# Three more gather slots, two fewer weight slots, and one ScalarE table set for Ln and Exp in a two-layer streaming trunk

## The chip, the core and the metric

The kernel runs on one core of a Trainium2 chip. The number is the time of one execution on the device in microseconds (us), the median of several runs of the same program. The core has TensorE (PE, matrix multiply), VectorE (DVE), ScalarE (ACT), GpSimd (POOL) and SyncE (SP). They run side by side and wait for each other by semaphores. Sixteen DMA engines move data between HBM and the on-chip memory SBUF; here GpSimd issues the gathers and SyncE issues the weight loads.

## What is computed

Two layers over two groups of tokens: one prompt of 256 frames and 8 running streams of 16 frames (128 tokens). Each layer is a mixer followed by a feed-forward part that looks up experts (PEER):

```python
h = rmsnorm(x, g_norm[l, 0]) * (1 + sc1) + sh1
z = h @ w_in[l]                       # split into pool, gMLP and attention parts
y = concat([pool_mix, gmlp_mix, diff_attn]) @ w_out[l]
x = x + gt1 * y
h2 = rmsnorm(x, g_norm[l, 1]) * (1 + sc2) + sh2
x = x + gt2 * peer_ffn(h2, w_pq[l], sub_keys[l], u_tab[l], v_tab[l])

def peer_ffn(...):
    # per token: 8 heads, top 16 of 128 x 2 keys, then top 16 of the sums: 128 experts
    a = einsum('tkd,td->tk', u_tab[ei], hx)   # 128 rows of u_tab per token
    w = gate * gelu(a)
    return einsum('tk,tkd->td', w, v_tab[ei]) # 128 rows of v_tab per token
```

The shifts, scales and gates (sh, sc, gt) come from a conditioning vector through a Silu and the matrices w_ada. For 384 tokens and two layers the feed-forward part reads 768 x 128 rows of each table, 4 KB a row.

## The kernel before

**Units and tiles.** There are four units, numbered n: layer 0 streams (unit 0), layer 0 prompt (1), layer 1 streams (2) and layer 1 prompt (3). A unit's dense part is `front(n)`: norm, projection (18 chunks of w_in), pool and gMLP maps, attention, w_out (8 chunks), second norm, then 16 chunks of w_pq with the keys and VectorE's top-k (`topk`, `experts`). Tokens are worked in tiles of 128: units 0 and 2 have one, units 1 and 3 two, six in all.

**Gathers.** For each tile GpSimd issues 128 gathers from u_tab and 128 from v_tab; one gather fetches 128 rows of 4 KB into one slot of a ring with `NR = 15` slots. VectorE forms the dot of a u slot with the tokens (L783) and frees the slot; TensorE takes v slots four at a time (`batch`, L1240) through the matrix Wd that ScalarE fills with the weights. `ORDER` fixes the order of all 1536 gathers by hand: u rows of a later tile alternate with v rows of an earlier one. Gather p uses slot p % NR and waits until gather p - NR has been consumed.

**Order.** Every engine runs its own program in order. `SPAN` and `COST` spread the steps of a front over the gathers of earlier tiles: at each step `tick` first consumes the gathers that are due, then does the step. A front on VectorE, TensorE and ScalarE thus holds up the gathers behind it, and the other way round. Front 0 has no gathers beside it, but 42 of the 48 loads of w_ada, 1 MB each, from GpSimd's queue, which have to be used before the first gather.

**Weights.** SyncE loads every chunk in the order of use (`load_w`, L365) into a ring of `NWR = 6` slots of 4.6 KB in each partition. A chunk waits for the chunk that had its slot: `used` names the semaphore, for w_pq the scores of that chunk (`sc_pe`), which TensorE works out one chunk later.

**ScalarE.** Copies out of PSUM, squares, Exp, and the reciprocal square root as Ln (L451) and Exp with scale -0.5 (L452). A function needs the table set that holds it; the compiler puts in a load where the set changes. Silu is used once (L455), Gelu once a tile (L501).

**Buffers.** A tile's output is copied out of PSUM into `ysb` (1024 numbers in each partition), turned by TensorE and added to x by VectorE (`outputs`, `turn_outputs`, `y_residual`). The same room holds `mpart`, a scratch of the modulation at the start. `hg[g]` is the normalised input of group g, 1024 numbers in each partition for the streams, 2048 for the prompt.

Of the kernel before, what the change touches and what calls it, by code (L numbers as in the profile page):

```python
# [11 lines left out]
ALU = mybir.AluOpType  # L12
# [3 lines left out]
DEPTH, D, P = 2, 1024, 128  # L16
SEQ, NB, NS, PAST = 256, 8, 16, 128
T = SEQ + NB * NS
KD = D // P
# [3 lines left out]
NMOD = 6  # L23
# [9 lines left out]
UNITS = 2 * DEPTH  # L33
WIDE = (P, SEQ)
NT = tuple(WIDE[n % 2] // P for n in range(UNITS))
T0 = tuple(sum(NT[:n]) for n in range(UNITS + 1))
# [25 lines left out]
    for _kind, _i in unit_chunks(_n):  # L62
        W_AT[_n, _kind, _i] = len(W_AT)
WSLOT = KD * P + NKEY
NWR = 6
MAPS = H * P + 2 * 64


# [7 lines left out]
OUTS = tuple(4 * n for n in range(UNITS + 1))  # L76


NR = 15
QUAD = 32  # L80

NFULL = 4 * 16
# [33 lines left out]
RES_OF = {t: p for p, t in RES_AT.items()}  # L116


T_NORM, T_Z, T_MAPS, T_LG, T_TURN, T_ONORM, T_OUT, T_NORM2, T_PQ, T_EXP = 0, 1, 19, 20, 22, 24, 26, 34, 35, 51
COST = [8] + [4] * ZN + [5] + [8, 8, 10, 10, 20, 6] + [4] * KD + [8] + [5] * (2 * PH) + [6] * 16  # L120

# [36 lines left out]
def build(nc, a, o):  # L158

    ctx = ExitStack()  # L160
    with ctx:
        here = [(nc.sbuf_base + 63) // 64 * 64]

        def at(name, shape, off, dt=F32):
            return nc.alloc_sbuf_tensor_at(name, [P] + shape, dt, offset=off)

        def room(size):
            here[0] += (size + 31) // 32 * 32
            return here[0] - (size + 31) // 32 * 32

        def own(name, shape, dt=F32):
            return at(name, shape, room(int(np.prod(shape)) * (2 if dt == BF16 else 4)), dt)
# [4 lines left out]
        hg = [own(f"h{g}", [KD, WIDE[g]]) for g in range(2)]  # L177
# [11 lines left out]
        gate = [own(f"gate{s}", [P]) for s in range(3)]  # L189
        eF = own("eF", [P])  # L190
        cT = own("cT", [KD, 32])
        YS = room(D * 4)
        ysb = at("ysb", [D], YS)
        wring = [own(f"wring{s}", [WSLOT]) for s in range(NWR)]
        G0 = room(NR * D * 4)
        ring = [at(f"ring{s}", [D], G0 + s * D * 4) for s in range(NR)]
        WD = room(P * QUAD * 4)
# [59 lines left out]
        oneh = at("oneh", [DIST], G0 + 19456)  # L257
        line = at("line", [DIST], G0 + 21504)
        relb = at("relb", [H], G0 + 23552)
        mpart = [at(f"mpart{s}", [512], YS + s * 2048) for s in range(2)]  # L260

        assert here[0] <= nc.sbuf_usable_end, (here[0], nc.sbuf_usable_end)
        ps = ctx.enter_context(nc.psum_tensor("ps", [P, 8, 512], F32))
        line_d = nc.dram_tensor("bias_line", (H, DIST), F32, kind="Internal").ap()

        def sem(name):
            return ctx.enter_context(nc.semaphore(name))

        def sems(name, n):
            return [sem(f"{name}{s}") for s in range(n)]  # L270

        ld_first, ld_const, ld_x, ld_hist, ld_bias, st_line, st_out = (sem(n) for n in ("ld_first", "ld_const", "ld_x", "ld_hist", "ld_bias", "st_line", "st_out"))
        ld_ada, ld_adp, ld_w, ld_r = sems("ld_ada", ADA_SP), sems("ld_adp", ADA_BUF), sems("ld_w", NWR), sems("ld_r", NR)
        silu_done, adm_pe, adm_ev, ada_tr, mods_done = (sem(n) for n in ("silu_done", "adm_pe", "adm_ev", "ada_tr", "mods_done"))
# [19 lines left out]
        htok_pe, u_dot, gelu_done, w_done, w_pe, wd_zero, wd_done = (  # L294
            sem(n) for n in ("htok_pe", "u_dot", "gelu_done", "w_done", "w_pe", "wd_zero", "wd_done"))
        v_pe, y_ev, y_pe, y_add = sem("v_pe"), sem("y_ev"), sem("y_pe"), sem("y_add")
# [18 lines left out]
        def chunk(n, kind, i):  # L315
            return wring[W_AT[n, kind, i] % NWR]

        def loaded(eng, n, kind, i):
            w = W_AT[n, kind, i]
            eng.wait_ge(ld_w[w % NWR], 16 * (w // NWR + 1))  # L320

# [15 lines left out]
        def _(sp):  # L337
# [20 lines left out]
            def load_w(n, kind, i):  # L358
                w = W_AT[n, kind, i]
                if w >= NWR:  # L360
                    used(sp, *every[w - NWR])
                dst = chunk(n, kind, i)
# [34 lines left out]
        @block.gpsimd  # L397
        def _(g):
            g.memset(brev[0][:, :, P:2 * P], NEG).then_inc(bias_init, 1)

            def toeplitz(k, q0, nq, k0, nk, first):

                src = bass.AP(line_d.tensor, DIST // 2 + first - (nq - 1), [[1, nq], [DIST, H], [1, nk]])
                g.dma_start(brev[k][q0:q0 + nq, :, k0:k0 + nk], src).then_inc(ld_bias, 16)

            def bias_windows():

                g.wait_ge(st_line, 16)
                g.wait_ge(bias_init, 1)
                toeplitz(1, 0, P, 0, P, 0)  # L410
                toeplitz(2, 0, P, 0, 2 * P, -P)
                for b in range(NB):
                    toeplitz(0, NS * b, NS, 0, PAST, -PAST)
                    toeplitz(0, NS * b, NS, PAST + NS * b, NS, 0)

            for x in range(ADA_SP, ADA_N):
                if x == KD:
                    bias_windows()
                if x >= ADA_BUF:
                    g.wait_ge(adm_pe, ADA_PREV[x] + 1)  # L420
                g.dma_start(wada[ADA_SLOT[x]][:], a["wada"][x // KD, x % KD]).then_inc(ld_adp[ADA_SLOT[x]], 16)  # L421
            g.wait_ge(flip_pe, 6)
            g.wait_ge(adm_pe, ADA_N)
            for p, (kind, n) in enumerate(ORDER):
                t, i = n // P, n % P
                if p >= NR:
                    before, m = ORDER[p - NR]
                    if before == "u":
                        g.wait_ge(u_dot, m + 1)
                    else:  # L430
                        g.wait_ge(v_pe, m // 4 + 1)
                if kind == "u":
                    if i * PARTS_OF[t] % P == 0:
                        g.wait_ge(eu_done, EP0[t] + i * PARTS_OF[t] // P + 1)
                    g.indirect_dma_start(ring[p % NR][:], None, a["u"], bass.IndirectOffsetOnAxis(ap=eU[t % 3][:, i:i + 1], axis=0)).then_inc(ld_r[p % NR], 16)  # L435
                else:
                    if i == 0:
                        g.wait_ge(ev_done, t + 1)
                    tok = QUAD * (i % 4) + i // 4
                    g.indirect_dma_start(ring[p % NR][:], None, a["v"], bass.IndirectOffsetOnAxis(ap=eV[t % 3][:, tok:tok + 1], axis=0)).then_inc(ld_r[p % NR], 16)  # L440

        @block.scalar
        def _(act):
            step = counted(act)

            def copy(dst, src, **k):
                return act.activation(dst, src, ACT.Copy, **k)  # L447
# [5 lines left out]

            act.wait_ge(ld_first, 16 * 4)
            act.activation(cT[:], cT[:], ACT.Silu).then_inc(silu_done, 1)  # L455
            act.wait_ge(line_pe, 1)
            step(copy(line[0:H, :], ps[0:H, 7, :]), line_ev)
            act.dma_start(line_d, line[0:H, :]).then_inc(st_line, 16)
# [40 lines left out]
            def gelu(t):  # L499
                act.wait_ge(u_dot, (t + 1) * P)  # L500
                act.activation(adot[t % 3][:], adot[t % 3][:], ACT.Gelu).then_inc(gelu_done, 1)  # L501

            def diagonals(t):

# [7 lines left out]
            def outputs(t):  # L512

                act.wait_ge(v_pe, NBATCH * (t + 1))
                if t:
                    act.wait_ge(y_add, t)
                copy(ysb[:], ps[:, 2:4, :].rearrange("p b d -> p (b d)")).then_inc(y_ev, 1)

            def root(n, w):
                act.wait_ge(ss_pe, 2 * n + w + 1)  # L520
# [196 lines left out]
        def _(dve):  # L717
            step = counted(dve)
            chain = dve_chain
            tt, ts, stt, red = nc.vector.tensor_tensor, nc.vector.tensor_scalar, nc.vector.scalar_tensor_tensor, nc.vector.tensor_reduce  # L720
# [70 lines left out]
            def y_residual(t):  # L791

                dve.wait_ge(y_pe, t + 1)
                m = mods[t // 3]
                row = 5 * KD
                x = xg[int(t % 3 > 0)]
                if t % 3:
                    cols = slice((t % 3 - 1) * P, (t % 3) * P)
                    for k in range(KD):
                        src = ps[:, 2 + k // 4, k % 4 * P:(k % 4 + 1) * P]  # L800
                        ins = stt(x[:, k, cols], src, m[:, row + k, 0:1], x[:, k, cols], ALU.mult, ALU.add)  # L801
                    step(ins, y_add)
                    return
                y = ysb[:].rearrange("p (k b s) -> p k b s", k=KD, b=NB)
                src = ps[:, 2:4, :].rearrange("p v (k b s) -> p (v k) b s", k=4, b=NB)
                step(tt(y, src, m[:, row:row + KD, 1:C9].unsqueeze(3).broadcast_to([P, KD, NB, NS]), ALU.mult), chain)
                step(tt(x[:].rearrange("p k n -> p (k n)"), x[:].rearrange("p k n -> p (k n)"), ysb[:], ALU.add), y_add)

            def spread(m, g, row, k0, k1):

# [13 lines left out]
            def front(n):  # L824
# [158 lines left out]
                tick(n, T_NORM2)  # L983
                norm(1)
                sc, _, sv, si = picking(n)

                def topk(u):
# [132 lines left out]
        def _(pe):  # L1120
            mm = nc.tensor.matmul
            idn = cst[:, C_ID:C_ID + P]
# [121 lines left out]
            def turn_outputs(t):  # L1244

                pe.wait_ge(y_ev, t + 1)
                for k in range(KD):
                    ins = nc.tensor.transpose(ps[:, 2 + k // 4, k % 4 * P:(k % 4 + 1) * P], ysb[:, k * P:(k + 1) * P], idn)  # L1248
                ins.then_inc(y_pe, 1)

            def front(n):
# [330 lines left out]
```

## Time and profile before

| | |
|---|---|
| median of three runs | 2464.87 us (2464.08 to 2469.27) |
| the profiled execution | 2461.61 us, span of its records 2459.6 us |
| VectorE, GpSimd, TensorE, ScalarE busy | 56%, 61%, 52%, 12% of the span |
| moved by DMA | 969.15 MB, mean 394 GB/s |
| share of the gathers' queue | 87.5% of the DMA engines' time |
| chain that ended last | DMA 29%, VectorE 27%, TensorE 24%, GpSimd 11% |

The span is the time from the first to the last instruction of the profiled execution; the run took 2.0 us more than it. The chain is followed back from the last instruction: at each step to what released it. Stretches are given in microseconds from the span's start. A row of idle time names the engine and line that ended it.

### The profile page before, as it was taken

Reading aid. Unit: us, or ns where it says so; the run is one execution under the profiler, and the core shown is the slowest. Engines: PE = TensorE matmul, PEld = TensorE weight load, DVE = VectorE, ACT = ScalarE, POOL = GpSimd, SP = SyncE. Lnnn points to the kernel's source line nnn. Section 1 sums busy time; section 2 is a strip of 40 time slices with the busy share of each in tenths; the row PEclk is TensorE's granted clock in tenths of the full one; section 3 lists DMA queues with packets and bytes.
Section 4 is the critical chain, followed back from the end, with each engine's and each line's share of the span. In section 5 each row is a group of like instructions: output and inputs, shape, how many; then the busy total and the mean of one; then the engine's idle time right before and its main releaser. Section 6 shows DMA issues by size and latency. Waiting matters only on the chain.

```text
span 2459.6 us, 21881 instructions
## 1 busy us (share of the span) xinstructions
PE 1269.5 (52%) x7582; PEld 712.8 (29%) x7582; DVE 1372.2 (56%) x3238; ACT 284.7 (12%) x620; POOL 1492.9 (61%) x1601
## 2 busy tenths in 40 slices
PE   5978756795300356465655385599500023333554
PEld 2657645551000333133321075466100000000111
DVE  1327999645599845445250479725499964443000
ACT  1222422110000111001000042221000000000000
POOL 2112556566776665666567665555777677777774
PEclk8989878897655677577778587799755556666887
DMA  9999899999999999999999999989999999999998
GB/s 378 390 417 334 328 399 389 409 408 398 409 409 378 374 408 409 409 410 409 401 409 409 409 409 402 380 341 389 379 410 409 350 410 409 409 409 409 409 409 333
DMA packets 260005, 969.15 MB, mean 394 GB/s; under 512 B 29780, under 2 KB 30804, under 8 KB 253496
## 3 DMA queue, kind: packets, MB, share of 16 engines
q0 software_dynamic: 227968, 850.53, 87.5%
q1 hardware_dynamic: 31920, 117.22, 12.3%
q8 instruction: 61, 1.00, 0.2%
q14 instruction: 48, 0.39, 0.0%
q10 hardware_dynamic: 8, 0.01, 0.0%
HBM read 962.38 MB, written 5.27 MB: 393 GB/s over the span
## 4 chain that ended last, share of the span: by engine, by line
DMA 29%; DVE 27%; PE 24%; POOL 11%; issue 6%; ACT 2%; SPq 0%; POOLq 0%; DVEq 0%; ACTq 0%
DVE ring L783 19%; DMA ring<-in_u,eU 14%; DMA ring<-in_v,eV 12%; POOL ring L440 9%; PE ps L1240 7%; PE ps L1451 6%; PE ps L1283 3%; POOL ring L435 3%; PE ps L1423 2%; PE ps L1141 1%; DMA wada<-in_wada 1%; DMA wring<-in_wpq 1%; DMA wring<-in_win 1%; PE ps L1440 1%; PE ps L1287 1%
## 5 line engine op out<-in xcount | busy, mean ns | idle before, releaser
L783 DVE CUSTOM_DVE_ANT_0 ring<-ring,ps 128x1024 f32<-128x1024 f32 x768 | 902.6, 1218 | 461.6 <-DMA ring<-in_u,eU 329.8
L435 POOL DMA_INDIRECT ring<-in_u,eU x768 | 729.3, 950 | 428.6 <-issue 164.9
L440 POOL DMA_INDIRECT ring<-in_v,eV x768 | 730.8, 952 | 338.6 <-issue 190.5
L1240 PE MATMUL ps<-ring,Wd 128*32 128x512 f32 x3072 | 535.6, 833 | 606.6 <-DMA ring<-in_v,eV 599.4
L1240 PEld LDWEIGHTS ps<-ring,Wd 128*32 128x32 f32 x3072 | 112.9, 135 | 955.9 <-issue 951.3
L1451 PE MATMUL ps<-h,wring 128*128 128x128 f32 (+1 forms) x1024 | 196.5, 349 | 23.6 <-ACT h L529 20.6
L1451 PEld LDWEIGHTS ps<-h,wring 128*128 128x128 f32 x1024 | 165.5, 204 | 82.4 <-issue 59.0
L1283 PE MATMUL ps<-h,wring 128*128 128x128 f32 (+1 forms) x768 | 145.8, 352 | 31.3 <-DVE h L847 13.5
L1283 PEld LDWEIGHTS ps<-h,wring 128*128 128x128 f32 x768 | 129.0, 210 | 54.4 <-issue 42.3
L1216 PE MATMUL ps<-cst,eF 128*128 128x128 f32 x6 | 2.6, 426 | 272.4 <-DVE eU L1104 272.4
L992 DVE MAX8 sv<-sc 128x8 f32<-128x128 f32 x160 | 40.6, 287 | 174.9 <-ACT sc L447 173.1
L421 POOL DMA_DIRECT2D wada<-in_wada x42 | 22.4, 535 | 174.3 <-PE ps L1141 174.3
L801 DVE SCALAR_TENSOR_TENSOR x<-ps,mods,x 128x128 f32<-128x128 f32 x32 | 8.6, 343 | 189.5 <-PE ps L1248 189.5
L1423 PE MATMUL ps<-h,wring 128*128 128x128 f32 (+1 forms) x512 | 99.9, 355 | 16.0 <-ACT rs L451 12.1
L1423 PEld LDWEIGHTS ps<-h,wring 128*128 128x128 f32 x512 | 84.9, 208 | 45.3 <-ACT rs L451 14.6
L1216 PEld LDWEIGHTS ps<-cst,eF 128*128 128x128 f32 x6 | 1.0, 168 | 277.5 <-DVE eU L1104 275.0
L1287 PEld LDWEIGHTS ps<-wring,h 128*128 128x128 f32 x576 | 67.7, 196 | 12.2 <-issue 8.3
L1287 PE MATMUL ps<-wring,h 128*128 128x128 f32 x576 | 69.0, 280 | 3.4 <-ACT vtok L447 3.4
L783 DVE DVE_READ_ACCUMULATOR2_ANT adot<- 128x1 f32 x768 | 63.2, 82 | 0.0
L1141 PE MATMUL ps<-wada,cT 128*32 128x512 f32 x384 | 56.1, 678 | 13.0 <-DMA wada<-in_wada 13.0
L447 ACT ACTIVATE ysb<-ps 128x1024 f32<-128x1024 f32 x6 | 6.1, 1024 | 388.4 <-PE ps L1240 388.4
L447 ACT ACTIVATE q<-ps 128x256 f32<-128x256 f32 (+1 forms) x48 | 16.7, 349 | 266.6 <-PE ps L1451 266.6
(206 smaller groups left out, 1094.8 us busy)
## 6 DMA issues: line engine op xcount, KB each, us to landing
wada<-in_wada POOLq DMA_DIRECT2D x42, 1024.0 KB, 12.1
wring<-in_win SPq DMA_DIRECT2D x72, 512.0 KB, 7.4
wring<-in_wpq SPq DMA_DIRECT2D x64, 576.0 KB, 7.3
wring<-in_wout SPq DMA_DIRECT2D x32, 512.0 KB, 7.5
ring<-in_u,eU POOLq DMA_INDIRECT x768, 8.6
ring<-in_v,eV POOLq DMA_INDIRECT x768, 9.2
wada<-in_wada SPq DMA_DIRECT2D x6, 1024.0 KB, 13.6
wring<-in_ckT SPq DMA_DIRECT2D x8, 512.0 KB, 6.9
```

The source lines that it names most:

```text
L435: g.indirect_dma_start(ring[p % NR][:], None, a["u"], bass.IndirectOffsetOnAxis(ap=eU[t % 3][:, i:i + 1], axis=0)).then_inc(ld_r[p % NR], 16)
L440: g.indirect_dma_start(ring[p % NR][:], None, a["v"], bass.IndirectOffsetOnAxis(ap=eV[t % 3][:, tok:tok + 1], axis=0)).then_inc(ld_r[p % N ...
L447: return act.activation(dst, src, ACT.Copy, **k)
L783: nc.vector.tensor_tensor_reduce(ring[p % NR][:], ring[p % NR][:], ps[:, 0:2, :].rearrange("p b d -> p (b d)"), 1.0, 0.0, ALU.mult, ALU.ad ...
L992: ins = nc.vector.max(sv[i][:, u, k], sc[i][:, u, :])
L1141: ins = mm(ps[32 * q:32 * q + 32, 2 + m % 2, :], cT[:, k, :], wada[ADA_SLOT[x]][:, q * 512:(q + 1) * 512], start=(k == 0), stop=(k == KD - ...
L1240: ins = mm(ps[QUAD * q:QUAD * q + QUAD, 2 + half, :], Wd[:, QUAD * q + c, :], ring[at4[q] % NR][:, half * 512:(half + 1) * 512], start=(c ...
L1283: ins = mm(ps[:, 4 + u % 2, 0:N], weight("z", u, k), h[:, k, :], start=(k == 0), stop=(k == KD - 1))
L1287: ins = mm(ps[:, 4 + u % 2, i * P:(i + 1) * P], h[:, k, i * P:(i + 1) * P], weight("z", u, k), start=(k == 0), stop=(k == KD - 1))
L1423: ins = mm(ps[:, 4 + c % 2, 0:N], weight("out", c, k), h[:, k, :], start=(k == 0), stop=(k == KD - 1))
L1440: ins = mm(ps[:, 6, i * P:(i + 1) * P], q2[u % 2][n == 0][:, i * P:(i + 1) * P], keys_, start=True, stop=True)
L1451: ins = mm(ps[:, 4 + u % 2, 0:N], weight("pq", u, k), h[:, k, :], start=(k == 0), stop=(k == KD - 1))
```

## The change

- The ring of gather slots grows from 15 to 18, the ring of weight slots shrinks from 6 to 4. One weight slot is 4608 bytes in each partition, one gather slot 4096.
- `ysb` has no room of its own any more. A tile's output is copied into `hg[0]` for the two tiles of the streams and into the first half of `hg[1]` for the four of the prompt, and turned from there. For the first tile of a prompt ScalarE also waits until the second tile's tokens have been turned (`htok_pe`), as they are read from the same buffer.
- `mpart` moves into gather slot 15. GpSimd waits with the gather into that slot until all twelve modulation rows are written (`mods_done`).
- ScalarE loads the set `natural_log_exp_and_others` by name behind Silu and behind the Gelus of tiles 0 to 3. No other load is left but those of Silu and Gelu.

```diff
-NWR = 6
+NWR = 4
...
-NR = 15
+NR = 18
...
+LOG_EXP = "natural_log_exp_and_others"
...
-        YS = room(D * 4)
-        ysb = at("ysb", [D], YS)
...
-        mpart = [at(f"mpart{s}", [512], YS + s * 2048) for s in range(2)]
+        mpart = [at(f"mpart{s}", [512], G0 + 61440 + s * 2048) for s in range(2)]
+        ysb = [hg[g][:].rearrange("p k n -> p (k n)")[:, 0:D] for g in range(2)]
...
             for p, (kind, n) in enumerate(ORDER):
                 t, i = n // P, n % P
+                if p == 15:
+                    g.wait_ge(mods_done, DEPTH * NMOD)
...
             act.activation(cT[:], cT[:], ACT.Silu).then_inc(silu_done, 1)
+            act.preload_act_table_set(LOG_EXP)
...
                 act.activation(adot[t % 3][:], adot[t % 3][:], ACT.Gelu).then_inc(gelu_done, 1)
+                if t < T0[UNITS - 1]:
+                    act.preload_act_table_set(LOG_EXP)
...
-                copy(ysb[:], ps[:, 2:4, :].rearrange("p b d -> p (b d)")).then_inc(y_ev, 1)
+                if t % 3 == 1:
+                    act.wait_ge(htok_pe, t + 2)
+                copy(ysb[int(t % 3 > 0)], ps[:, 2:4, :].rearrange("p b d -> p (b d)")).then_inc(y_ev, 1)
```

ScalarE, front 3, a normalisation of the queries and keys in the projection. `qkT` holds them, `rs` the reciprocal roots. Before:

```order
L582 ACTIVATE sq_115<-qkT_105 128x512 [waits z_ev]
L447 ACTIVATE qkT_105<-ps 128x256 [waits z_pe]
L451 ACT_TABLE_LOAD
L451 ACTIVATE rs<-ps,cst 128x512 [waits qkss]
L452 ACT_TABLE_LOAD
L452 ACTIVATE rs<-rs 128x512 [waits qkms]
L447 ACTIVATE qkT_105<-ps 128x256 [waits z_pe]
L582 ACTIVATE sq_115<-qkT_105 128x512 [waits z_ev]
```

In the changed kernel:

```order
L589 ACTIVATE sq_115<-qkT_105 128x512 [waits z_ev]
L449 ACTIVATE qkT_105<-ps 128x256 [waits z_pe]
L453 ACTIVATE rs<-ps,cst 128x512 [waits qkss]
L454 ACTIVATE rs<-rs 128x512 [waits qkms]
L449 ACTIVATE qkT_105<-ps 128x256 [waits z_pe]
L589 ACTIVATE sq_115<-qkT_105 128x512 [waits z_ev]
```

The two loads ahead of Ln and Exp are gone; so it is at each of the reciprocal roots, and of 68 loads in the program 11 are left.

GpSimd, the gathers of the first tile around the end of the ring; `u_dot` counts VectorE's dots. Before:

```order
L435 DMA ring12_100<-in_u,eU0_67 128x1024
L435 DMA ring13_101<-in_u,eU0_67 128x1024
L435 DMA ring14_102<-in_u,eU0_67 128x1024
L435 DMA ring0_88<-in_u,eU0_67 128x1024 [waits u_dot]
L435 DMA ring1_89<-in_u,eU0_67 128x1024 [waits u_dot]
L435 DMA ring2_90<-in_u,eU0_67 128x1024 [waits u_dot]
L435 DMA ring3_91<-in_u,eU0_67 128x1024 [waits u_dot]
```

In the changed kernel:

```order
L437 DMA ring12_97<-in_u,eU0_67 128x1024
L437 DMA ring13_98<-in_u,eU0_67 128x1024
L437 DMA ring14_99<-in_u,eU0_67 128x1024
L437 DMA ring15_100<-in_u,eU0_67 128x1024 [waits mods_done]
L437 DMA ring16_101<-in_u,eU0_67 128x1024
L437 DMA ring17_102<-in_u,eU0_67 128x1024
L437 DMA ring0_85<-in_u,eU0_67 128x1024 [waits u_dot]
L437 DMA ring1_86<-in_u,eU0_67 128x1024 [waits u_dot]
L437 DMA ring2_87<-in_u,eU0_67 128x1024 [waits u_dot]
```

The wait for the first dot moves three gathers back, and a wait for the modulation rows stands at the sixteenth gather.

SyncE, the first chunks of w_pq in front 0; `wo_pe` counts chunks of w_out used, `sc_pe` scores done. Before:

```order
L388 DMA x1_53<-in_x1 128x2048
L365 DMA wring5_87<-in_wpq 128x1152 [waits wo_pe]
L365 DMA wring0_82<-in_wpq 128x1152 [waits wo_pe]
L365 DMA wring1_83<-in_wpq 128x1152 [waits wo_pe]
L365 DMA wring2_84<-in_wpq 128x1152 [waits wo_pe]
L365 DMA wring3_85<-in_wpq 128x1152 [waits wo_pe]
L365 DMA wring4_86<-in_wpq 128x1152 [waits wo_pe]
L365 DMA wring5_87<-in_wpq 128x1152 [waits sc_pe]
L365 DMA wring0_82<-in_wpq 128x1152 [waits sc_pe]
```

In the changed kernel:

```order
L388 DMA x1_53<-in_x1 128x2048
L365 DMA wring3_84<-in_wpq 128x1152 [waits wo_pe]
L365 DMA wring0_81<-in_wpq 128x1152 [waits wo_pe]
L365 DMA wring1_82<-in_wpq 128x1152 [waits wo_pe]
L365 DMA wring2_83<-in_wpq 128x1152 [waits wo_pe]
L365 DMA wring3_84<-in_wpq 128x1152 [waits sc_pe]
L365 DMA wring0_81<-in_wpq 128x1152 [waits sc_pe]
```

The fifth chunk of w_pq, not the seventh, is the first to wait for the scores of another chunk of w_pq.

## Rows read from the trace of the kernel before

**Rows 1.** The page: DMA busy tenths and rate in 40 equal slices.

```profile
DMA  9999899999999999999999999989999999999998
GB/s 378 390 417 334 328 399 389 409 408 398 409 409 378 374 408 409 409 410 409 401 409 409 409 409 402 380 341 389 379 410 409 350 410 409 409 409 409 409 409 333
```

**Rows 2.** Stretches: length; PE, PEld, DVE, ACT, POOL busy (count); PEclk; DMA share; GB/s.

```profile
224.00:280.00 56.00, 40.23 (x171) 33.22 (x163) 45.42 (x143) 18.92 (x32) 26.85 (x28) 0.90 0.80 297
350.00:410.00 60.00, 34.66 (x130) 26.86 (x131) 57.98 (x114) 16.57 (x35) 35.62 (x38) 0.69 1.00 377
780.00:865.00 85.00, 25.68 (x162) 21.52 (x162) 72.73 (x123) 8.95 (x18) 52.94 (x55) 0.63 0.95 360
1520.00:1765.00 245.00, 177.69 (x966) 111.59 (x967) 138.49 (x474) 44.20 (x118) 141.34 (x147) 0.83 0.97 371
1900.00:1955.00 55.00, 0.47 (x1) 0.18 (x1) 54.28 (x94) 1.87 (x3) 33.07 (x34) 0.50 0.91 342
1955.00:2440.00 485.00, 193.57 (x1008) 42.40 (x1010) 167.25 (x284) 2.45 (x5) 355.51 (x380) 0.69 1.03 409
```

**Rows 3.** Waits of GpSimd for slots: us in total, times, longest.

```profile
POOL ring L435 <- DVE adot L783: 157.5, 177, 19.8
...
POOL ring L440 <- PE ps L1240: 115.5, 67, 8.9
```

**Rows 4.** ScalarE by line: busy us, mean ns, idle before, releaser.

```profile
L451 ACT ACT_TABLE_LOAD x30 | 38.5, 1283 | 17.8 <-DVE qkT L877 10.7 <-DVE h L968 6.6
L452 ACT ACT_TABLE_LOAD x30 | 38.5, 1283 | 0.5
```

**Rows 5.** The chain of waits, 161 to 263 us: start, length, what.

```profile
161.40 24.42 DMA wring<-in_wpq
...
193.09 1.79 PE ps L1451 x16
...
195.10 1.79 PE ps L1451 x16
...
230.67 1.28 ACT L452
...
246.37 0.24 DVE mods L738
...
262.80 1.22 DVE ring L783
```

**Rows 6.** The chain of waits, 1399 to 1743 us: start, length, what.

```profile
1399.10 7.71 DMA ring<-in_v,eV
...
1424.20 1.28 ACT L452
...
1473.47 1.28 ACT L451
...
1475.47 1.28 ACT L452
...
1568.36 1.28 ACT L451
...
1620.08 1.28 ACT L452
...
1633.76 3.65 PE ps L1451 x16
...
1639.71 3.65 PE ps L1451 x16
...
1742.36 6.84 DMA ring<-in_v,eV
```

**Rows 7.** Weight loads of the stretch 1640 to 1692 us, issue to landing.

```profile
DMA to landing us min/median/max: 6.8/7.9/8.4
```

**Rows 8.** Weight loads of the stretch 186 to 208 us, issue to landing.

```profile
DMA to landing us min/median/max: 4.7/4.9/11.3
```

**Rows 9.** Weight loads of the stretch 400 to 412 us, issue to landing.

```profile
DMA to landing us min/median/max: 13.6/13.9/14.1
```

More of the change, by code:

```diff
@@ L803, in y_residual @@
                     return
-                y = ysb[:].rearrange("p (k b s) -> p k b s", k=KD, b=NB)
+                y = ysb[0].rearrange("p (k b s) -> p k b s", k=KD, b=NB)
                 src = ps[:, 2:4, :].rearrange("p v (k b s) -> p (v k) b s", k=4, b=NB)
                 step(tt(y, src, m[:, row:row + KD, 1:C9].unsqueeze(3).broadcast_to([P, KD, NB, NS]), ALU.mult), chain)
-                step(tt(x[:].rearrange("p k n -> p (k n)"), x[:].rearrange("p k n -> p (k n)"), ysb[:], ALU.add), y_add)
+                step(tt(x[:].rearrange("p k n -> p (k n)"), x[:].rearrange("p k n -> p (k n)"), ysb[0], ALU.add), y_add)
             def spread(m, g, row, k0, k1):
@@ L1247, in turn_outputs @@
                 for k in range(KD):
-                    ins = nc.tensor.transpose(ps[:, 2 + k // 4, k % 4 * P:(k % 4 + 1) * P], ysb[:, k * P:(k + 1) * P], idn)
+                    ins = nc.tensor.transpose(ps[:, 2 + k // 4, k % 4 * P:(k % 4 + 1) * P], ysb[int(t % 3 > 0)][:, k * P:(k + 1) * P], idn)
                 ins.then_inc(y_pe, 1)
```

## The prediction, made before the changed kernel ran

> **What bounds the kernel now.** I read the page's forty slices first: the DMA line stands at 8 or 9 in every slice, while its GB/s line stands near 409 and falls to 328 in some of them [rows 1]. So the kernel is paced by bytes: between 1955 and 2440 us it moves 409 GB/s and nothing else matters there [rows 2]. One gather is 128 rows of 4 KB, 0.524 MB, so 1.28 us at that rate. The second view gives the rate by stretch, and what a stretch lost is its length times (1 - rate/409): 224 to 280 lost 15.3 us, 350 to 410 4.7, 780 to 865 10.2, 1520 to 1765 22.8 and 1900 to 1955 9.0 [rows 2]. Only these losses, some smaller ones, the start and the tail can be won; the bytes stay.
>
> The third view says why the rate falls: GpSimd, which issues the gathers, waits for VectorE's dot to free a slot (157.5 us in 177 waits, the longest 19.8) or for TensorE's batch to do so (115.5 us in 67) [rows 3]. In the lulls all 15 slots hold rows that have landed while VectorE or TensorE is busy with a layer's front. The last view is the chain of waits: between its DMA steps at 1399.10 and 1742.36 it holds no DMA step, but matmuls, VectorE work and ScalarE table loads [rows 6]. I call a piece between two waits for a landing a computing stretch.
>
> **Three more gather slots.** Within a computing stretch consumers never wait for data, so its length is set by compute; at its end GpSimd is as far ahead as the ring allows, 18 rows in place of 15. The DMA then has three gathers less to move before the next wait: 3 x 1.28 = 3.84 us, once per computing stretch however many lulls lie in it, and never more than the stretch lost. The five stretches named lose more than that, so 5 x 3.84 = 19.2 us. Bounds: 0, if something else stops GpSimd; in a stretch with two or three lulls another 3.84 for each after the first, if consumers catch up with the DMA in between. VectorE is busy 72.7 of 85 us at 780 to 865 and 54.3 of 55 at 1900 to 1955 [rows 2], so I see little catching up and take one each.
>
> **Two weight slots fewer.** 1.05 MB less lies ahead, 2.56 us of DMA. In steady work this costs no bytes: the weights are two chunks less ahead at the start of a stretch and at its end. The price is latency. A w_pq chunk's slot comes free with its scores, one chunk later, so with four slots a load has two periods before TensorE needs it. In the 256-token fronts the period is 1639.71 - 1633.76 = 5.95 us, so 11.9 us [rows 6], and weights landed in 6.8 to 8.4 us there [rows 7]: hidden, with 3.5 us to spare. A projection chunk has three periods of 3.65 us, 10.95: hidden too. In the first front the period is 195.10 - 193.09 = 2.01 us, so two are 4.0, and a load takes 4.9 [rows 5, 8]. Three chunks then need 4.9 + 2.0 = 6.9 us instead of 6.0, about 0.3 us a chunk over some six, until the products of the modulation weights lengthen the period: 2 us. Ahead of that the chain waits 24.42 us for a w_pq chunk behind modulation weights [rows 5]; a request two chunks later there, and the cache chunks that fill all four slots, cost 0 to 7 us more, since the queue is full of data that is needed anyway. I take 2 for that, nearer the low end because the data ahead of it has to come whatever the order. Sum for the first front: +4, bounds 0 and 9.
>
> **ScalarE's tables.** Each square root is a Ln and an Exp, and each had its own load: 30 and 30 of 1283 ns [rows 4]. In the order of the changed kernel 11 loads are left, of 68. So ScalarE is spared 57 x 1.283 = 73 us, but it is idle most of the span, and only loads on the chain in a computing stretch count. In the long one five stand there, at 1424.20, 1473.47, 1475.47, 1568.36 and 1620.08 [rows 6]: 6.4 us. Bounds 0 (VectorE or TensorE is late next) and 6.4; I take 6.4, as each stands between two engines that wait for it and the stretch has 22.8 us of lost DMA time to take it up. One at 230.67, ahead of the first dot, counts 1.28 [rows 5]. Loads before 161 go into the 24.42 us wait. In 350 to 410 the slots alone nearly use up the loss, so nothing more there. The four new loads behind Gelu come while VectorE multiplies by the gate and TensorE turns the weights; without that cover each would cost 1.28.
>
> The trace also answers what a load costs beyond itself: from the one at 1473.47 to the next at 1475.47 lie 2.00 us, so 0.72 is left for the Ln of 128x512 between them and for anything that the load leaves behind [rows 6]. The Trainium skill, "ScalarE: Activation LUTs", What ACT_TABLE_LOAD costs, adds a drain of some 1.38 us to the load, 2.66 us for a switch. By that price the five would give an estimated 13.3 us; 0.72 us has no room for such a drain, so the measured price stands.
>
> **Small edits, at nothing.** The copies of a tile's output, the transposes and the residual keep their shape and only change buffer. For the second tile ScalarE also waits until the third tile's tokens are turned, which happened some hundred rows earlier; behind it on ScalarE is the copy that TensorE's transposes want, so a real wait would show there. The gather into slot 15 waits for the last modulation row, since a scratch buffer lies in that slot. That write ends at 246.6 [rows 5], and the first dot is at 262.80: before, this gather waited for the first dot. Behind it on GpSimd are only gathers.
>
> **The sum.** The first stretch: -3.84 - 1.28 + 4 = -1.1. 350 to 410, 780 to 865, 1900 to 1955: -3.84 each, -11.5. The long one: -3.84 - 6.4 = -10.2. Together -22.9 us. The profiled execution took 2461.6 us (span 2459.6 and 2.0 around it), which becomes 2438.7; against the median of 2464.87 the forecast is 2442.0.
>
> **Rivals.** (1) The lulls pay more than once. Where a stretch has two or three lulls and consumers reach the DMA's front in between, the ring refills and each lull gains: at most one more at 780, two more in the long stretch and one more at 1900, 15.4 us, so 2427 (and 2424 if the first front loses little). For it: GpSimd stalls several times in each. Against it: VectorE's busy shares. 0.13.
>
> (2) The weights' lead is paid in every stretch: if the two chunks missing had to be fetched in each of the five, 5 x 2.56 = 12.8 us of the gain goes, 2455. Against it: the lead is the same at both ends. 0.12.
>
> (3) Nothing to measure: as (2), and the table loads uncover a path equally long (VectorE is near full in parts of the long stretch), 6.4 us less: 2461. 0.06.
>
> (4) Slower: the weight queue chokes in the two 256-token fronts. Where gathers restart in a burst a weight load took 13.6 to 14.1 us [rows 9]. If more gathers in flight made 14 us usual, w_pq would run at (14 + 5.95)/3 = 6.65 us a chunk, +0.70 for 16, and the projection at (14 + 3.65)/4 = 4.41, +0.76 for 18: 25 us a front, 50 in two, less 22.9: 2492. It begins at a landing time of 10.95 us, in the projection, and has eaten the whole gain at 12.6. Against it: weights landed within 8.4 us although up to 15 gathers were queued [rows 7]. 0.05. By the Trainium skill, "DMA: Bandwidth & Descriptors", Queues, rings and completion order, an engine takes packets from its queue rows in turn, so more gathers in their own row should not hold up the weights' row; the landing times agree with that.
>
> **How the numbers follow.** The forecast has 0.64: 2442, by its bounds 2434 (no loss in the first front) to 2453 (9 us there and half the table gain). Rivals 0.13, 0.12, 0.06 and 0.05. The range 2427 to 2456 takes in (1) and (2) and leaves out (3) and (4) and some of the edges. A measurement of this kernel can tell about 0.2%, 4.9 us, from no change. Faster: 0.64 + 0.13 and nearly all of (2), 0.88. Same: 0.07, slower: 0.05.
>
> **What would show it.** Right: at 350 to 410 the rate close to 409; GpSimd's waits for slots down by some 20 us in total; the chain between the two DMA steps some 6 us shorter; the first dot some 2.7 us later than 262.80, with 18 gathers issued ahead of it. Wrong: weights landing later than 9 us in the 256-token fronts, TensorE waiting for them, or lulls unchanged with GpSimd waiting for something that is not a slot.

## The result, and the profile after

The changed kernel takes 2453.72 us, the median of 6 runs (2449.58 to 2455.24), beside 2464.47 us for the kernel before on the same chip. The ratio is 0.9957 with a 95% interval of 0.9945 to 0.9969: 10.75 us faster, where 22.9 us were forecast. The time lies inside the range, but the gain is under half of the forecast. The profiled execution took 2454.19 us (span 2452.3).

The page after, DMA busy tenths and rate in 40 slices (before: [rows 1]); the fourth slice, 184 to 245 us, fell from 334 to 290 GB/s:

```profile
DMA  9998999999999999999999999999999999999998
GB/s 379 369 380 290 358 408 398 410 409 409 409 409 405 372 390 408 409 410 409 409 409 409 409 409 409 386 358 409 377 410 409 374 410 409 409 409 409 409 409 333
```

Two stretches of [rows 2] after (columns as there), and one more, 117 to 131 us:

```profile
117.00:131.00 14.00, 14.00 (x115) 5.80 (x107) 3.13 (x4) 0.60 (x1) 1.06 (x2) 0.50 1.01 399
...
350.00:410.00 60.00, 32.13 (x114) 24.33 (x115) 57.79 (x112) 13.57 (x43) 33.19 (x36) 0.62 1.02 400
...
1900.00:1955.00 55.00, 0.47 (x1) 0.18 (x1) 54.28 (x94) 1.87 (x3) 35.86 (x36) 0.50 0.95 369
```

The same early stretch in the kernel before:

```profile
117.00:131.00 14.00, 7.22 (x79) 3.48 (x72) 7.44 (x16) 4.04 (x16) 2.11 (x4) 0.81 1.02 419
```

In the lulls the rate rose as expected: 377 to 400 GB/s at 350 to 410, 342 to 369 at 1900 to 1955. But TensorE is busy in all of the 14.0 us at 117 to 131, at a granted clock of 0.50, where it was busy for 7.2 at 0.81.

GpSimd's waits for slots after (us, times, longest; before: [rows 3] and two smaller rows below):

```profile
POOL ring L442 <- PE ps L1247: 197.0, 110, 8.5
...
POOL ring L437 <- DVE adot L790: 148.3, 220, 14.0
...
POOL ring L442 <- DVE adot L790: 16.9, 21, 5.8
...
POOL ring L437 <- PE ps L1247: 2.4, 4, 0.6
```

And before:

```profile
POOL ring L435 <- PE ps L1240: 90.2, 55, 8.4
...
POOL ring L440 <- DVE adot L783: 32.7, 83, 4.1
```

Together 395.9 us before and 364.6 after: 31 us less waiting for VectorE and TensorE to free a slot. The longest wait for VectorE is 14.0 us, not 19.8. ScalarE's table loads after (before: 60 on two lines, [rows 4], and 8 more):

```profile
L504 ACT ACT_TABLE_LOAD x5 | 6.4, 1283 | 0.1
...
L506 ACT ACT_TABLE_LOAD x4 | 5.1, 1283 | 0.1
```

With one each at Silu and behind it, eleven loads are left. The chain of waits from 105 to 276 us (start, length, what; before: [rows 5]):

```profile
107.38 9.33 DMA wring<-in_ckT
...
116.75 1.08 PE ps L1357 x16
...
129.22 0.70 DVE lg L955
...
171.17 20.36 DMA wring<-in_wpq
...
206.09 5.86 DMA wring<-in_wpq
...
217.57 9.89 DMA wring<-in_wpq
...
274.22 1.22 DVE ring L790
```

The first dot comes at 274.22 us, not at 262.80: 11.4 us late, where 2.7 were forecast. The chain holds three waits for w_pq chunks where it had one, and a new wait of 9.33 us, from issue to landing, for a cache-key chunk (`in_ckT`, stored keys that the attention's logits read). TensorE's timeline around that wait (start, busy us, line, what, idle before and what ended it):

```profile
111.09 1.07 PE L1148 MATMUL ps<-wada,cT 128*32 128x512 f32 x8
112.09 0.64 PE L1357 MATMUL ps<-wring,qpad 64*32 64x128 f32 x16
...
116.75 1.08 PE L1357 MATMUL ps<-wring,qpad 64*32 64x128 f32 x16 [3.60 <-DMA wring<-in_ckT]
...
128.39 0.79 PE L1359 MATMUL ps<-qkT 64*128 64x128 f32 x2
```

The same part of the logits in the kernel before:

```profile
112.77 0.64 PE L1350 MATMUL ps<-wring,qpad 64*32 64x128 f32 x16
...
119.28 0.49 PE L1352 MATMUL ps<-qkT 64*128 64x128 f32 x2
```

The same 16 matmuls of L1357 take 0.64 us before the 3.60 us of idle time and 1.08 after it. The chain from 1390 to 1800 us (before: [rows 6], with no DMA step between 1399 and 1742):

```profile
1397.08 11.45 DMA ring<-in_v,eV
...
1452.40 26.09 DMA ring<-in_u,eU
...
1488.41 26.82 DMA ring<-in_u,eU
```

Where the kernel before had a piece of some 335 us without a wait for a landing, the changed one waits for a gather at 1452 and again at 1488: the chain has met the DMA.

Where the time went is read best from when each gather is used up. The first column is the place in the order of gathers, the second the time in the kernel before, then the change in the changed kernel:

```
first u row      264.0  +11.4
gather   96      409.8   +8.4
gather  144      486.6   +3.5
gather  384      819.9   +5.0
gather  456      925.5   +3.6
gather  768     1390.1   +1.7
gather  816     1457.1   -3.8
gather  864     1539.6   +2.1
gather  960     1707.0   +0.2
gather 1056     1831.5   -3.8
gather 1200     2018.1   -7.1
last v row      2450.8   -7.3
```

It loses 11.4 us before the first gather is used and then wins it back in steps of 3 to 5 us at the lulls. Around 1457 it is 5.5 us better for a moment and has lost that again by 1540.

### The profile page after: what moved, and what is told of

Read it like the earlier page. It is cut to its first block, busy times and chain, and to the rows that moved or that the text cites. A ratio compares the mean times of both kernels' runs of the same rounds, so it can differ in the third digit from the quotient of the medians.

```text
span 2452.3 us, 21824 instructions
## 1 busy us (share of the span) xinstructions
PE 1271.5 (52%) x7582; PEld 712.2 (29%) x7582; DVE 1371.2 (56%) x3238; ACT 211.7 (9%) x563; POOL 1494.5 (61%) x1601
## 4 chain that ended last, share of the span: by engine, by line
DMA 31%; DVE 27%; PE 19%; POOL 13%; issue 7%; ACT 1%; SPq 1%; POOLq 0%; DVEq 0%; ACTq 0%
DVE ring L790 19%; DMA ring<-in_v,eV 17%; DMA ring<-in_u,eU 11%; POOL ring L442 10%; PE ps L1247 7%; PE ps L1458 5%; POOL ring L437 4%; DMA wring<-in_win 2%; PE ps L1430 2%; PE ps L1290 1%; DMA wring<-in_wpq 1%; PE ps L1148 1%; DVE pick L1105 1%; DVE eq L1103 1%; PE ps L1264 1%
## 5 line engine op out<-in xcount | busy, mean ns | idle before, releaser
L1290 PE MATMUL ps<-h,wring 128*128 128x128 f32 (+1 forms) x768 | 145.9, 353 | 28.3 <-DVE h L854 11.5
L1002 DVE FIND_INDEX8 si<-sv,sc 128x8 uint32<-128x128 f32 x160 | 44.0, 285 | 0.0
## 6 DMA issues: line engine op xcount, KB each, us to landing
wada<-in_wada POOLq DMA_DIRECT2D x42, 1024.0 KB, 10.8
```

Of the source, the lines that this page charges most:

```text
L1002: ins = nc.vector.max_index(si[i][:, u, k], sv[i][:, u, k], sc[i][:, u, :])
L1290: ins = mm(ps[:, 4 + u % 2, 0:N], weight("z", u, k), h[:, k, :], start=(k == 0), stop=(k == KD - 1))
```

## The experiments

Medians of 4 to 12 runs each; the ratios are to runs of the kernel before on the same chip (2463.56 us for the first four experiments, 2464.68 for the last four). A ratio of 0.001 is 2.46 us. The first dot is from the profiled execution, one of each kernel.

```
kernel          row slots  weight slots      loads  median us  ratio [95% interval]      first dot
before          15         6                 68     2464.47    1                         262.80
changed         18         4                 11     2453.72    0.9957 [0.9945, 0.9969]   274.22
e1_tables       15         6                 11     2463.02    0.9994 [0.9985, 1.0003]   264.22
e2_nwr4         15         4                 68     2475.45    1.0044 [1.0029, 1.0058]   273.84
e5_nr15         15         4                 11     2470.52    1.0024 [1.0015, 1.0034]   275.51
e4_six_first    18         6, then 4         11     2445.02    0.9922 [0.9907, 0.9937]   264.67
e7_maps         18         4, maps apart     11     2448.51    0.9941 [0.9927, 0.9954]   268.74
e9_six_pq       18         4, 6 for w_pq 0   11     2451.88    0.9949 [0.9935, 0.9962]   271.03
e3_no_tables    18         4                 68     2457.53    0.9973 [0.9963, 0.9982]   272.55
e8_more_tables  18         4                 131    2499.58    1.0147 [1.0131, 1.0162]   293.02
```

In the expectations "my theory" is the one formed from the two traces: the weight slots cost far more in the first front than forecast, the row slots pay as forecast, the table loads give little. The rival is the prediction's own sum.

### One part alone: the table loads

```diff
 (the kernel before)
             act.activation(cT[:], cT[:], ACT.Silu).then_inc(silu_done, 1)
+            act.preload_act_table_set(LOG_EXP)
...
                 act.activation(adot[t % 3][:], adot[t % 3][:], ACT.Gelu).then_inc(gelu_done, 1)
+                if t < T0[UNITS - 1]:
+                    act.preload_act_table_set(LOG_EXP)
```

> The kernel before with one part of the change alone: the log-exp table set loaded by name behind Silu and four Gelus; 15 row slots and 6 weight slots stay. The prediction's sum gives this part -6.4 (five loads in the long computing stretch) and -1.28 (one load ahead of the first dot): 2464.5 - 7.7 = 2457. My theory after the result: the loads near 1424 to 1476 lie in time in which the DMA queues were full, the one at 1568 beside VectorE's dots, so what they give is waited for again; only the first front and scraps are left, -1 to -3: 2461.5 to 2463.5. Its trace should then hold some 11 table loads, and in the chain between 1400 and 1743 waits for gathers (some 26 us) that the kernel before does not have there.

Measured: 0.9994 [0.9985, 1.0003], a gain of 1.5 us that may be none. 7.7 us lies outside the interval (its end is 3.7). So 57 loads fewer, 73 us of ScalarE's time, are worth next to nothing here. Between 1410 and 1530 its chain now holds a wait for a gather of 22.91 us at 1494.33, where the chain before held none. Its first dot is at 264.22, 1.4 us later than before and not 1.28 earlier: the load ahead of it is gone from the chain, but in this execution TensorE starts the w_pq chunks at 183.47, and before it started them at 179.64. So a difference of a microsecond or two between two first dots is not to be read closely.

### One part alone: the weight slots

```diff
 (the kernel before)
-NWR = 6
+NWR = 4
```

> The kernel before with 4 weight slots in place of 6 and nothing else. The prediction's sum gives this +4 (bounds 0 to 9): 2468.5. My theory after the result: some 12 us in the first front alone (the first dot late by as much), of it some 9 in front of the w_pq chunks, where the cache chunks fill all four slots, TensorE waits for one of them and its granted clock falls to half, and some 3.7 in the w_pq chunks, which then come one after the other; nothing later gives it back, since gathers pace the rest: 2476 (2473 to 2479). The first dot should stand at some 274 us in place of 262.8, and TensorE's granted clock near 0.5 around 117 to 131 us.

Measured: 1.0044 [1.0029, 1.0058], 10.8 us slower; the first dot at 273.84. The early stretch shows the same half clock as in the changed kernel:

```profile
117.00:131.00 14.00, 13.94 (x114) 6.00 (x114) 2.81 (x4) 0.60 (x1) 1.05 (x2) 0.50 0.99 390
```

So nearly all of the first front's loss comes from the weight slots alone: 11.0 us of the first dot in this kernel, 11.4 in the changed one. The prediction took 4, with bounds 0 and 9; the measured value lies above both, and its interval, 7.1 to 14.3 us, leaves out the 4 but not the 9.

### Taking back the row slots

```diff
 (the changed kernel)
-NR = 18
+NR = 15
+        MP = room(D * 4)
...
-        mpart = [at(f"mpart{s}", [512], G0 + 61440 + s * 2048) for s in range(2)]
+        mpart = [at(f"mpart{s}", [512], MP + s * 2048) for s in range(2)]
```

> The changed kernel with 15 row slots in place of 18; 4 weight slots and the named table loads stay. The prediction gives three slots 5 x 3.84 = 19.2, so by it this kernel takes 19.2 longer than the changed one: 2473. If the slots paid less (in the changed kernel's gain of 10.75 the weights cost no more than the forecast 4 and the tables give 7.7, which leaves 7 for the slots), it takes 2461. My theory: the slots paid as forecast, 2472 to 2474, with the DMA rate at 350 to 410 us back from about 400 to about 377 GB/s.

Measured: 1.0024 [1.0015, 1.0034], 16.5 us longer than the changed kernel by the ratios (0.0067), give or take some 4. Two stretches of [rows 2] in it:

```profile
350.00:410.00 60.00, 30.22 (x105) 22.45 (x104) 57.47 (x113) 13.15 (x42) 32.88 (x35) 0.57 1.00 386
1900.00:1955.00 55.00, 0.47 (x1) 0.18 (x1) 54.28 (x94) 1.87 (x3) 33.08 (x34) 0.50 0.94 356
```

At 1900 to 1955 the rate is 356 where 18 slots have 369, and at 350 to 410 it is 386 and not 400 (377 was expected: the weights' delay moves the stretch). In the changed kernel a gather is used earlier than in this one by 1.3 us at the first, 3.6 at gather 96, 6.6 at 144, 11.5 at 432, 10.1 at 960, 12.6 at 1056, 12.8 at 1152 and 16.6 at 1200. So the slots pay in steps of some 2 to 4 us, where 3.84 was forecast for each stretch; the long stretch gave 1 to 2.5, as one counts from gather 432 or 960 to 1056.

### Giving the first front its slots back

```diff
 (the changed kernel)
+W_FIRST = [4, 5]
...
+    return w < W_AT[0, "pq", 15]
...
+        wring += [at(f"wfirst{s}", [WSLOT], off) for s, off in enumerate((G0 + 65536, HG[1],))]
```

Each chunk gets the slot used longest ago, of six up to w_pq chunk 14 of unit 0, of four behind it; slot 4 lies in the room of row slots 16 and 17, which no gather needs so early, slot 5 in the prompt's idle `hg[1]`.

> The changed kernel, with six weight slots while the first layer's front runs: the two more lie in room that is idle until its last w_pq chunk has been used (row slots 16 and 17, which no gather needs yet, and the idle group's buffer of normalized tokens); from then on four. By my theory the first front's loss of some 12 us goes but for the last w_pq chunk: first dot at 262 to 265 us in place of 274, and the end some 10 us earlier than in the changed kernel: 2443 (2441 to 2446). By the prediction's sum only some 4 is to be had: 2450. If the early gain is swallowed by the DMA queues, which have the same bytes to move: 2453, with the first dot early and the end not.

Measured: 0.9922 [0.9907, 0.9937], 2445.02 us, 8.6 us faster than the changed kernel and 19.2 faster than the one before; the two intervals do not meet. Its stretches at 117 and 1900 us, and its chain ahead of the first dot:

```profile
117.00:131.00 14.00, 7.26 (x78) 3.96 (x75) 6.92 (x15) 4.04 (x16) 2.12 (x4) 0.86 1.02 417
...
1900.00:1955.00 55.00, 2.44 (x9) 1.75 (x9) 52.63 (x90) 1.87 (x3) 38.60 (x40) 0.50 0.97 380
```

```profile
151.67 30.61 DMA wfirst<-in_wpq
...
264.67 1.22 DVE ring L815
```

TensorE is busy 7.26 us again at a clock of 0.86, the chain has one wait for a w_pq chunk as in [rows 5], and the first dot is at 264.67. The early gain reaches the end: it is not waited away in the queues. This version beats both kernels.

### Which part of the first front: the cache-key chunks

```diff
 (the changed kernel)
+W_FIRST = [4]
+ALONE = (W_AT[0, "maps", 0],)
```

Slot 4, in row slot 16's room, takes the first unit's maps chunk and nothing else.

> The changed kernel, with a fifth weight slot for one chunk only: the first layer's maps chunk lies in a room of its own (row slot 16's place, which no gather needs yet), so that the four cache-key chunks cycle over the four slots without waiting for the maps. All else, the w_pq chunks too, has four slots. My theory: the wait for the fourth cache-key chunk (9.3 us in the chain at 107.4) is what the first front loses most by, since TensorE also falls to half its clock behind it; without it the logits end near 120 us in place of 129, the first dot stands some 9 us earlier (265), and the end comes to 2446 (2444 to 2449). Rival: the w_pq chunks wait in full DMA queues anyway (for 20.4 us before the first of them), so an earlier start of the logits is waited away there, and only their cadence counts: first dot at 272 to 274 us, time 2453.

Measured: 0.9941 [0.9927, 0.9954], 2448.51; the first dot at 268.74, between what the two theories gave. The clock in the early stretch is back:

```profile
117.00:131.00 14.00, 7.23 (x78) 4.11 (x75) 6.92 (x15) 4.05 (x17) 2.11 (x4) 0.81 1.01 416
```

but the chain has a new wait, for a cache-value chunk, and still three for w_pq:

```profile
120.49 18.77 DMA wring<-in_cv
...
166.20 19.90 DMA wring<-in_wpq
...
196.09 4.94 DMA wring<-in_wpq
...
211.85 10.06 DMA wring<-in_wpq
```

The logits are done near 120 us, as before the change, and the value chunk is then 18.77 us from its issue to its landing. So 5.5 us of the first dot hang on the cache-key wait, not 9: the value chunks and the w_pq chunks take the rest. The time, 3.9 us less by the ratios, give or take some 4.5, can't be told from the changed kernel's; the first dot and the clock can.

### Which part of the first front: the w_pq chunks

```diff
 (the changed kernel)
+W_FIRST = [4, 5]
...
+    return W_AT[0, "pq", 0] <= w < W_AT[0, "pq", 15]
```

> The counterpart: the changed kernel with six weight slots for the first layer's w_pq chunks 0 to 14 alone; the maps, the cache chunks and the output chunks have four. My theory: only the cadence of the w_pq chunks is mended, which in the changed kernel added some 3.7 us to a delay of 9: first dot at 270.5 us (269 to 272) and 2450 (2448 to 2452). Rival (the cadence counts and the logits' delay is waited away): first dot near 264, time 2443 to 2445.

Measured: 0.9949 [0.9935, 0.9962], 2451.88, with the first dot at 271.03, 3.2 us earlier than in the changed kernel. The time alone can't be told from the changed kernel's; the first dot and the chain can: one wait for w_pq is left, and the one for the cache keys stands.

```profile
106.88 10.10 DMA wring<-in_ckT
...
170.02 25.30 DMA wring<-in_wpq
...
271.03 1.22 DVE ring L815
```

5.5 and 3.2 us make 8.7, and both together (the six slots of the first front) gave 9.55. So, by these first dots, the loss of the first front is about two parts of cache chunks to one of w_pq cadence; the smaller part is only about twice the 1.4 us by which the first dot of e1 differs from that of the kernel before.

### The table loads taken back, and more of them

```diff
 (the changed kernel)
             act.activation(cT[:], cT[:], ACT.Silu).then_inc(silu_done, 1)
-            act.preload_act_table_set(LOG_EXP)
...
                 act.activation(adot[t % 3][:], adot[t % 3][:], ACT.Gelu).then_inc(gelu_done, 1)
-                if t < T0[UNITS - 1]:
-                    act.preload_act_table_set(LOG_EXP)
```

> The changed kernel without the loads by name, so that each square root's Ln and Exp has a load of its own again (68 loads in place of 11); 18 row slots and 4 weight slots stay. By the prediction's sum 7.7 us are lost: 2461. My theory, by the run with the table loads alone, which gained 1.4 us (an interval from -0.7 to 3.7): 2453.7 to 2456.

Measured: 0.9973 [0.9963, 0.9982], 3.9 us longer than the changed kernel by the ratios, give or take some 4: between the two theories, with both just inside the uncertainty. A third pair has the same difference: the kernel with 15 row slots and named loads (e5) is 4.9 us shorter by the ratios than the one with four weight slots alone (e2), give or take some 4, small edits included. With the 1.5 us of the first table run, whose interval is the narrowest, the loads are worth some 2 to 3 us; 7.7 is ruled out in the kernel before, and only just reached or allowed by the two pairs with four weight slots. The trace tells where they go; its execution, 2454.45 us, is one of the fastest of ten, so the 3.9 us itself is not in it. Its chain holds the loads of the long stretch again:

```profile
1424.74 1.28 ACT L454
...
1473.59 1.28 ACT L453
...
1475.59 1.28 ACT L454
...
1490.53 25.61 DMA ring<-in_u,eU
```

Gather 816 is used 4.0 us later than in the changed kernel, gather 864 only 0.9 later; gather 960 is 2.6 later, and gather 1032 0.3. At 1490.53 the chain waits for a gather whose landing, 1490.53 + 25.61 = 1516.1, is within 1 us of the changed kernel's, 1488.41 + 26.82 = 1515.2. The loads are on the chain, and still, in these two executions, nothing is won by taking them away.

```diff
 (the changed kernel, in rsqrt)
+                act.preload_act_table_set("gelu_and_others")
+                act.preload_act_table_set(LOG_EXP)
                 step(act.activation(dst, src, ACT.Ln, ...), taken)
+                act.preload_act_table_set("gelu_and_others")
+                act.preload_act_table_set(LOG_EXP)
                 return act.activation(dst, dst, ACT.Exp, scale=-0.5)
```

> The changed kernel with loads added: ahead of each Ln and of each Exp of a square root ScalarE loads Gelu's table set and then the log-exp set again, 131 loads in all in place of 11 (the kernel before had 68). By the prediction's prices (5 loads in the long stretch and one ahead of the first dot, 1.28 us each, twice over): 15.4 us more, 2469. My theory: time in which the DMA queues are full takes up the delay; only the first front, where the w_pq chunks or the first dot wait for ScalarE, pays: 2455 to 2460.

Measured: 1.0147 [1.0131, 1.0162], 2499.58: both theories missed. From 11 to 68 loads the kernel loses some 2 to 3 us; from 68 to 131 it loses some 43 (the ratios differ by 0.0174), over half of what the 63 loads take (63 x 1.283 = 81 us). The chain of the first front shows why, around the root at 68 us:

```profile
68.37 1.28 ACT L453
...
69.66 1.28 ACT L454
...
70.96 0.69 ACT rs L455
...
71.67 1.28 ACT L456
...
72.95 1.28 ACT L457
```

All four loads of the root are on the chain, 5.1 us, and so are the four at 82 us. In the changed kernel the chain passes over the same roots on TensorE and a weight chunk:

```profile
57.08 13.01 DMA wring<-in_win
...
70.22 2.02 PE ps L1290 x16
```

With two loads a root (e3) the chain still passes over these two roots, on a weight chunk from 64.13 and on TensorE from 74.42; at the next root, from 93.62, it holds both loads. So these two roots have a cover of roughly two loads: what lies under it costs next to nothing, and over the whole kernel more than half of what goes beyond is paid. Beside e3, 20.5 us of the loss are there at the first dot and 44.7 at the last row; where the rest arises was not followed up.

The four loads and the Ln also show what a switch costs beyond the load: 69.66 to 70.96 is 1.30 us from the second load to the Ln, 1.28 of it the load. The Trainium skill, "ScalarE: Activation LUTs", What ACT_TABLE_LOAD costs, adds a drain of some 1.38 us to the load for every switch to another set. These rows, where each load is of another set, have no room for one.

## Why the prediction was wrong, by its own steps

**Three more row slots: their size held.** 19.2 us forecast, 16.5 (give or take 4) measured, in steps of 2 to 4 us. That "once per computing stretch" held in the main, but the long stretch gave 1 to 2.5 us and not 3.84; why is not shown. Rival (1), lulls that pay more than once, is not what the runs show.

**Two weight slots fewer: the term that failed.** "Sum for the first front: +4, bounds 0 and 9": 10.8 measured (7.1 to 14.3), clear of the 4. Its cadence part ("2 us") was about right: 3.2 us of the first dot. What was mis-sized most is the second part ("a request two chunks later there, and the cache chunks that fill all four slots ... I take 2"). The reason given, that the queue is full of data that is needed anyway, looks at bytes; the chain there is one of TensorE. The fourth cache-key chunk waits for the maps' slot, TensorE stands idle for 3.6 us, and the logits then run at half the clock: from 116.75 to 129.20 us it needs 12.45 us for what it did before from 112.77 to 119.77, 7.0 us. Of a delay of 9.4 us at the end of the logits, 3.6 is the wait and 5.4 the clock; 5.5 survives as far as the first dot, where 2 were taken. The clock is a cost that the prediction did not have at all. In the 256-token fronts the sum was right: the loads of the stretch of [rows 7] landed in

```profile
DMA to landing us min/median/max: 6.8/7.6/8.4
```

with 18 row slots, and no wait for a weight chunk stands in the chain there. One load of that front did land later than the 9 us named as a sign of being wrong, the first w_pq chunk, 14.20 us from its issue at 1600.57, but TensorE came to it only at 1626.76. Rivals (2) and (4) did not come: e2's delay is 11.0 us at the first gather, 11.2 at gather 384 and 13.7 at the last row, so the lead is not paid in every stretch. By the Trainium skill, "DMA: Bandwidth & Descriptors", Queues, rings and completion order, a DMA engine takes packets from its queue rows in turn. The landing times agree: with three more gathers in the other row the median is 7.6 us, and it was 7.9.

**The tables: wrong too.** 7.7 us forecast (6.4 in the long stretch, 1.28 ahead of the first dot), some 2 to 3 measured. That "each stands between two engines that wait for it" was true: the loads were on the chain. The step that failed is the other half: "the stretch has 22.8 us of lost DMA time to take it up". The first three loads lie at 1424 to 1476, and the DMA loses nothing from 1230 to 1520: it moves 409 GB/s in both kernels. Consumers that come 4 us sooner only wait for the next gather there. The loss that was counted lies behind 1520, where two of the five loads stand. The bounds 0 and 6.4 held the value; the choice of the upper one was wrong.

**Small edits:** nothing in the trace speaks against zero. The gather into slot 15 waits 1.1 us for the modulation rows, ahead of the first dot, and 18 gathers are issued before the first is used.

**The sum, then.** -16.5, +10.8 and some -2 to -3 make some -8 to -9, against -10.6 measured with an interval of 3 us to either side. With the first front's slots given back, -16.5 and -2 to -3 stand beside 19.2 measured, so little else is left to explain. The direction and the range held; the size failed because the weights' cost was taken too low and the tables' gain at its upper bound.

## What to carry to other kernels

A ring's depth is set by its tightest moment, and that can be a start-up with another rhythm than the steady work: look for the place where one kind of chunk fills the whole ring while another kind keeps its slot, and lend the ring idle room there. Here an instruction on the chain of waits was worth its time only up to the next wait for a landing, so compare the lost DMA time of exactly the piece between it and that wait. Work that cost next to nothing when it was there can cost over half of its time when doubled: cover is a size, not a yes or no.

## What the runs showed of the hardware

The changed kernel's stretches of [rows 2]'s view ahead of the wait for the cache keys and behind the logits:

```profile
104.00:112.00 8.00, 8.00 (x96) 3.11 (x88) 1.60 (x4) 0.62 (x2) 2.73 (x6) 1.00 0.94 354
131.00:145.00 14.00, 9.41 (x80) 6.09 (x80) 5.24 (x14) 5.49 (x22) 1.58 (x3) 0.62 0.94 375
```

TensorE's granted clock was 1.00 (2.4 GHz) from 104 to 112 us, while TensorE was busy without a gap, and 0.50 (1.2 GHz) behind an idle time of 3.60 us. It stayed at 0.50 over the 14 us from 117 to 131 although TensorE was again busy without a gap in them. In the four kernels with the wait taken away or not there (before, e1, e4, e7) the same stretch has 0.78 to 0.86 and 7.2 to 7.4 us of busy time; in those with it (the changed kernel, e2, e3, e5, e9), 0.50 and 13.9 to 14.0; in e8 the wait comes 5.5 us later, so its stretch can't be set beside them. A wait of 3.6 us thus cost 9.0 at the end of the logits. The kernel before has the low level too, behind an idle time of 6.78 us that ends at 130.40: 0.50 from 130 to 136 us and 1.00 from 136 to 142. In the changed kernel it is 0.50 from 117 to 135. So the longer idle time had the shorter stretch of low clock behind it; what ends one is not shown.
